# First feed-forward of a decoder layer as two stages of seven half-size block products

## The edit

The two projections are each written as a 2 x 2 block product and done with seven block products in place of eight (operands A11 to A22 of the weights, B11 to B22 of the data). For the up-projection a hidden tile of 128 columns has rows a and b of `w_in`, two halves of the 1024 input channels, and two halves of the tokens (516, in two banks of 258). Four sums of weight quarters (S1 to S4) are made by VectorE for each of the 22 tiles; four sums of data quarters (T1 to T4) are made once from the normed `x0`. VectorE combines the seven results in a tile's buffers. One up product is 4 x 3 x 2 matmuls of 258 columns, 154 products in all. The hidden tiles and their four sums (made by GpSimd, `g_sums`) are stored to DRAM and read back in the down stage, which has 7 rounds of 11 steps (`DORDER`), one step being 8 x 3 matmuls of 258 columns into 8 banks. There GpSimd makes the low parts of the inner (data) tiles (`d_low_g`) and VectorE those of the weights. The `ada` sums take two groups at a time, 15 pairs in the up stage and 2 in the down stage; each `pair_ops` is one operation on 256 columns. All 8 lead groups of `ada` products are now done ahead of the first up product. The units of the mixer's key products are 4 of 258 columns.

```diff
-W3 = T // 3
-UNITS = [(0, W3), (W3, W3), (2 * W3, W3)]
-WP = SEQ - 2 * W3
+TH = T // 2
+U = TH // 2
+NU = 4
+UNITS = [(U * n, U) for n in range(NU)]
 DFF = 2816
+NF = DFF // P
...
+DVE_G = LEAD_G + 2
+NPAIR = (NG - DVE_G) // 2
+PAIR_OPS = 2 * KT * 2
+UP_PAIRS = 14
...
+OP_OF = {1: "A11", 2: "A12", 3: "S4", 4: "A22", 5: "S1", 6: "S2", 7: "S3"}
+X_OF = {1: "B11", 2: "B21", 3: "B22", 4: "T4", 5: "T1", 6: "T2", 7: "T3"}
+X_ORDER = ["B11", "B21", "T2", "T3", "T1", "T4", "B22"]
+X_PLACE = ["T1", "T4", "B22", "T3", "B11", "T2", "B21"]
+QUARTER = {"A11": 0, "A12": 1, "A21": 2, "A22": 3}
...
+def up_products():
+    seq = [(1, 0), (1, 1), (1, 2), (2, 0), (2, 1)]
+    for b in range(NF):
+        seq += [(i, b) for i in ((6, 7, 5, 4, 3) if b < 2 else (6, 2, 7, 5, 4, 3) if b == 2 else (1, 6, 2, 7, 5, 4, 3))]
+    return seq
...
+def op_lo_on_pool(q):
+    i, b = UPS[q]
+    return i in (1, 4) or q < EARLY
...
+DORDER = [1, 2, 7, 6, 4, 5, 3]
+FRESH = (1, 7, 4, 5)
...
+DS = 6
+BANK_ORDER = [4, 5, 6, 7, 2, 3, 0, 1]
...
+def stagger(n):
+    return 9 if n < len(DORDER) - 1 else 7
...
+        def op_low(eng, q):
+            pool = op_lo_on_pool(q)
+            lo = op_lo_pool if pool else op_lo_dve
+            eng.wait_ge(*op_hi_done(q + 1))
+            eng.tensor_tensor(op_lo[q % NS][:, :], op_source(q), op_hi[q % NS][:, :].bitcast(F32), ALU.subtract).then_inc(*lo.up())
...
+        def x_part(o):
+            return x0[:, 0 if o[1] == "1" else 4:4 if o[1] == "1" else KT, 0 if o[2] == "1" else TH:TH if o[2] == "1" else T]
...
+                def g_load(q):
+                    n, j = divmod(q, FB)
+                    d_gone(sp, q)
+                    if n == 0:
+                        sp.wait_ge(*g_stored(112 * (j + 1)))
+                    sp.dma_start(dg_raw[q % DS][:, :], I["g_ops"][G_KIND.index(X_OF[DORDER[n]]), j]).then_inc(dg_in[q % DS].sem, 16)
+                    if DORDER[n] in STREAMED:
+                        sp.dma_start(dw_raw[q % DS][:, :], I["down_stream"][STREAMED[DORDER[n]], j]).then_inc(dw_in[q % DS].sem, 16)
...
+                def g_sums(b):
+                    j = b // 2
+                    pool.wait_ge(*h2_made(b + 1))
+                    if j:
+                        pool.wait_ge(*g_stored(112 * j))
+                    else:
+                        pool.wait_ge(*done("adaT", 9))
+                    pool.tensor_tensor(g_of("T1"), g_of("B12"), g_of("B11"), ALU.subtract).then_inc(*g_made.up())
+                    pool.wait_ge(*g_made.now())
+                    pool.tensor_tensor(g_of("T3"), g_of("B22"), g_of("B12"), ALU.subtract).then_inc(*g_made.up())
+                    pool.tensor_tensor(g_of("T2"), g_of("B22"), g_of("T1"), ALU.subtract).then_inc(*g_made.up())
+                    pool.wait_ge(*g_made.now())
+                    pool.tensor_tensor(g_of("T4"), g_of("T2"), g_of("B21"), ALU.subtract).then_inc(*g_made.up())
+                for t, (i, b) in enumerate(UPS):
+                    q = t + 4
+                    if EARLY <= q < NUP and op_lo_on_pool(q):
+                        op_low(pool, q)
+                    if i == 3 and b % 2:
+                        g_sums(b)
...
+                def d_low_g(q):
+                    s = q % DS
+                    pool.wait_ge(*d_hi_g(q + 1))
+                    pool.tensor_tensor(dg_lo[s][:, :], dg_raw[s][:, :], dg_hi[s][:, :].bitcast(F32), ALU.subtract).then_inc(*d_lo_g.up())
+                for q in range(ND):
+                    d_low_g(q)
...
+                def d_high(q):
+                    n, j = divmod(q, FB)
+                    if q < DS:
+                        act.wait_ge(*done("up", D_AFTER[q], NF - 1))
+                    if n == 0:
+                        act.wait_ge(*r_in[j](16))
+                    elif DORDER[n] in (7, 6, 3):
+                        act.wait_ge(*d_made(down_made(q)))
+                    elif DORDER[n] in STREAMED:
+                        act.wait_ge(*dw_in[q % DS](16 * stream_turn(q)))
+                    d_gone(act, q)
+                    act.activation(dw_hi[q % DS][:, :], d_w_source(q), ACT.Copy).then_inc(*d_hi_w.up())
+                    act.wait_ge(*dg_in[q % DS](16 * (q // DS + 1)))
+                    act.activation(dg_hi[q % DS][:, :], dg_raw[q % DS][:, :], ACT.Copy).then_inc(*d_hi_g.up())
...
+                def part_sum(kind, b):
+                    q = UP_AT[{"S1": 5, "S2": 6, "S3": 7, "S4": 3}[kind], b]
+                    op_freed(dve, q)
+                    raw, out = up_raw[b % 2], op_raw[q % NS][:, :]
+                    if kind == "S1":
+                        dve.wait_ge(*up_raw_in[b % 2](16 * (b // 2 + 1)))
+                        ins = dve.tensor_tensor(out, raw[:, QUARTER["A21"], :], raw[:, QUARTER["A22"], :], ALU.add)
+                    elif kind == "S3":
+                        ins = dve.tensor_tensor(out, raw[:, QUARTER["A11"], :], raw[:, QUARTER["A21"], :], ALU.subtract)
+                    elif kind == "S2":
+                        dve.wait_ge(*s_made(s_count("S1", b)))
+                        ins = dve.tensor_tensor(out, op_raw[UP_AT[5, b] % NS][:, :], raw[:, QUARTER["A11"], :], ALU.subtract)
+                    else:
+                        dve.wait_ge(*s_made(s_count("S2", b)))
+                        ins = dve.tensor_tensor(out, raw[:, QUARTER["A12"], :], op_raw[UP_AT[6, b] % NS][:, :], ALU.subtract)
+                    ins.then_inc(*s_made.up())
+                    assert s_made.n == s_count(kind, b)
...
+                def gathered(i, b):
+                    s, at = halves_of(s_at(b)[:, :]), up_banks(i, b)
+                    f = b % 2
+                    dve.wait_ge(*done("up", i, b))
+                    if i == 6:
+                        dve.wait_ge(*s_kept(b + 1))
+                        if b:
+                            dve.wait_ge(*h2_made(b))
+                        dve.tensor_tensor(halves_of(u2[:, :]), s, both_banks(at), ALU.add).then_inc(*u2_made.up())
+                    if i == 7:
+                        dve.tensor_tensor(s, s, both_banks(at), ALU.add).then_inc(*u3_made.up())
+                    if i == 5:
+                        dve.wait_ge(*u3_made(b + 1))
+                        if b >= 2:
+                            dve.wait_ge(*g_stored(112 * (b // 2)))
+                        dve.tensor_tensor(halves_of(hid1[:, f, TH:T]), s, both_banks(at), ALU.add).then_inc(*c22_made.up())
+                    if i == 4:
+                        dve.wait_ge(*c22_made(b + 1))
+                        dve.tensor_tensor(s, s, both_banks(at), ALU.subtract).then_inc(*c21_made.up())
+                    if i == 3:
+                        dve.tensor_tensor(halves_of(u2[:, :]), halves_of(u2[:, :]), both_banks(at), ALU.add).then_inc(*c12_made.up())
+                def hidden(i, b):
+                    f = b % 2
+                    if i == 4:
+                        dve.wait_ge(*sa_kept(b + 1))
+                        dve.wait_ge(*c21_made(b + 1))
+                        dve.tensor_tensor(hid1[:, f, 0:TH], sa_buf[f][:, :], s_at(b)[:, :], ALU.mult).then_inc(*h1_made.up())
+                    if i == 3:
+                        dve.wait_ge(*c12_silu(b + 1))
+                        dve.wait_ge(*c22_made(b + 1))
+                        dve.tensor_tensor(hid1[:, f, TH:T], hid1[:, f, TH:T], u2[:, :], ALU.mult).then_inc(*h2_made.up())
...
+                def d_low(q):
+                    s = q % DS
+                    dve.wait_ge(*d_hi_w(q + 1))
+                    dve.tensor_tensor(dw_lo[s][:, :], d_w_source(q), dw_hi[s][:, :].bitcast(F32), ALU.subtract).then_inc(*d_lo.up())
+                for t, (i, b) in enumerate(UPS):
+                    if t < GENERIC:
+                        continue
+                    gathered(i, b)
+                    for kind, f in S_STEPS.get(t, ()):
+                        part_sum(kind, f)
+                    if t + 4 < NUP:
+                        if not op_lo_on_pool(t + 4):
+                            op_low(dve, t + 4)
+                    hidden_first = i == 4
+                    ops = ADA_STEPS.get(t, [])
+                    for e in ops[:2]:
+                        pair_ops(dve, e)
+                    if hidden_first:
+                        hidden(i, b)
+                    for e in ops[2:]:
+                        pair_ops(dve, e)
+                    if i == 3:
+                        hidden(i, b)
+                    if t >= NUP - 4:
+                        d_low(t - (NUP - 4))
+                    if t in ADA_TURNS:
+                        pair_turned(*ADA_TURNS[t])
...
+                def evacuate(n):
+                    kind = DORDER[n]
+                    for pos in range(8):
+                        uu, m = divmod(pos, 4)
+                        bank = BANK_ORDER[pos]
+                        src = ps[:, bank, 0:U]
+                        dve.wait_ge(*done("dn", n, pos))
+                        if n in DOWN_TURNS:
```

(172 more changed lines are left out.)

1132 lines of the change are left out of this document (704 added, 428 removed).

## What the kernel has to compute

```python
def swiglu(h, w_in, w_out):          # w_in 1024 x 5632, w_out 2816 x 1024
    a, b = jnp.split(h @ w_in, 2, axis=-1)
    return (jax.nn.silu(a) * b) @ w_out
...
    cs = jax.nn.silu(c)
    ada = (cs @ w_ada[l] + b_ada[l]).reshape(B, N_ADA, D_MODEL)
    h = modulate(rmsnorm(x, g_ffn1[l]), sh1, sc1)
    x = x + 0.5 * gt1[:, None] * swiglu(h, w_ffn1_in[l], w_ffn1_out[l])
    h = modulate(rmsnorm(x, g_mix[l]), sh2, sc2)
    out, buf, C, n, m, v = token_mixer(h, ...)
    x = x + gt2[:, None] * out
    h = modulate(rmsnorm(x, g_ffn2[l]), sh3, sc3)
    x = x + 0.5 * gt3[:, None] * swiglu(h, w_ffn2_in[l], w_ffn2_out[l])
```

## The kernel as it stood

| | us busy | share of the span | instructions |
|---|---|---|---|
| TensorE matmul (PE) | 1341.6 | 94% | 9001 |
| TensorE weight load (PEld) | 1301.2 | 91% | 9001 |
| VectorE (DVE) | 913.8 | 64% | 1750 |
| ScalarE (ACT) | 456.5 | 32% | 651 |
| GpSimd (POOL) | 355.8 | 25% | 114 |

### Profiler output for the unedited kernel

One profiled execution on the slowest core, in us unless ns is written; L12 is line 12 of the kernel. 1 busy time (PEld: TensorE's weight loads), 2 busy tenths in 40 slices (PEclk: granted clock), 3 DMA queues, 4 the chain that ended last, 5 costly groups with the idle time before them and its releaser, 6 DMA issues.

```text
span 1432.9 us, 21591 instructions; the slowest of 8 cores (1425.7 to 1432.9 us)
## 1 busy us (share of the span) xinstructions
PE 1341.6 (94%) x9001; PEld 1301.2 (91%) x9001; DVE 913.8 (64%) x1750; ACT 456.5 (32%) x651; POOL 355.8 (25%) x114
## 2 busy tenths in 40 slices
PE   1799999999999999999999989789999999979997
PEld 1599999999999999999999979678989899869887
DVE  4734959595959585868323678744554445676775
ACT  4331111111111111121121544554352534645563
POOL 1112121212121212122222333444123031424341
PEclk9799999999999999999999999979999999989999
DMA  8624232323233232422020012313232222568761
GB/s 275 228 79 136 89 118 89 118 90 117 105 102 118 89 128 78 143 78 105 30 88 30 19 41 86 144 62 109 81 127 55 114 82 101 198 169 273 232 223 43
DMA packets 26960, 164.49 MB, mean 115 GB/s; under 512 B 3944, under 2 KB 5096, under 8 KB 8176
## 3 DMA queue, kind: packets, MB, share of 16 engines
q1 hardware_dynamic: 26864, 163.12, 34.3%
HBM read 160.37 MB, written 2.74 MB: 114 GB/s over the span
## 4 chain that ended last, share of the span: by engine, by line
PE 81%; DVE 10%; ACT 4%; issue 3%; DMA 1%; POOL 1%; SPq 0%; DVEq 0%; ACTq 0%
PE ps L1781 21%; PE ps L1782 21%; PE ps L1783 21%; PE ps L1790 5%; PE ps L1791 5%; ACT w_hi L606 2%; PE ps L1991 2%; DMA xT<-in_xT 1%; PE ps L1827 1%; DVE w_lo L612 1%; DVE kk L1472 1%; DVE norm_ring L677 1%; POOL w_lo L612 1%; DVE hx L697 1%; PE ps L1981 1%
## 5 line engine op out<-in xcount | busy, mean ns | idle before, releaser
L612 POOL TENSOR_TENSOR w_lo<-w_raw,w_hi 128x2048 fp32r<-128x2048 f32 x66 | 317.1, 4811 | 950.9 <-ACT w_hi L606 950.9
L1781 PE MATMUL ps<-hx,w_hi 128*128 128x344 f32 x1248 | 404.6, 324 | 0.0
L1782 PE MATMUL ps<-hx,w_hi 128*128 128x344 f32 x1248 | 400.8, 321 | 0.0
L1783 PE MATMUL ps<-hx,w_lo 128*128 128x344 f32 x1248 | 398.5, 319 | 0.0
L1781 PEld LDWEIGHTS ps<-hx,w_hi 128*128 128x128 f32 x1248 | 235.5, 189 | 2.5 <-issue 2.2
L1782 PEld LDWEIGHTS ps<-hx,w_hi 128*128 128x128 f32 x1248 | 235.2, 188 | 0.2
L1783 PEld LDWEIGHTS ps<-hx,w_lo 128*128 128x128 f32 x1248 | 235.3, 189 | 0.0
L606 ACT ACTIVATE w_hi<-w_raw 128x2048 fp32r<-128x2048 f32 x102 | 193.1, 1906 | 107.0 <-DMA w_raw<-in_w_stream 106.8
L1305 DVE SCALAR_TENSOR_TENSOR xT<-ps,gate,xT 128x336 f32<-128x336 f32 (+1 forms) x352 | 160.6, 483 | 72.6 <-PE ps L1783 72.5
L1781 PE MATMUL ps<-g_hi,w_hi 128*128 128x344 f32 x528 | 170.2, 322 | 0.0
L1783 PE MATMUL ps<-g_hi,w_lo 128*128 128x344 f32 x528 | 169.7, 321 | 0.0
(11 more groups left out here) (254 smaller groups left out, 2048.4 us busy)
## 6 DMA issues: line engine op xcount, KB each, us to landing
w_raw<-in_w_stream SPq DMA_DIRECT2D x102, 1024.0 KB, 6.1
ada_raw<-in_ada_stream SPq DMA_DIRECT2D x44, 1024.0 KB, 6.2
xT<-in_xT SPq DMA_DIRECT2D x8, 516.0 KB, 10.8
c<-in_c SPq DMA_DIRECT2D x4, 257.0 KB, 5.9
out_c_own<-c_out SPq DMA_DIRECT2D x4, 257.0 KB, 5.0
out_c_smp<-cs_out SPq DMA_DIRECT2D x4, 257.0 KB, 6.0
out_y<-y_sb SPq DMA_DIRECT2D x4, 136.0 KB
ln_g<-in_ln SPq DMA_DIRECT2D x1, 512.0 KB, 8.5
```

The source lines that it names most:

```text
L612: eng.tensor_tensor(w_lo[SLOT[i]][:, :], w_raw[SLOT[i]][:, :], w_hi[SLOT[i]][:, :].bitcast(F32), ALU.subtract).then_inc(*lo.up())
L1781: pe.matmul(out, sh, mh, start=(first and j == 0), stop=False)
L1782: pe.matmul(out, sh, ml, start=False, stop=False)
L1783: ins = pe.matmul(out, sl, mh, start=False, stop=(last and j == end))
```

## On the chip

The edit cost 6.7% of the run time.

The changed kernel takes 1531.24 us (median of 4 runs), the kernel before 1433.93 us beside it: a ratio of 1.0675, 95% interval 1.0654 to 1.0696, so 6.75% slower. The times are medians of all executions of a kernel, and each ratio leaves out the executions in which one die ran more than 1% longer at a lower clock, such as one of these four at 1570.39 us. The profiled execution took 1529.6 us, its slowest core spanned 1527.9 us.

The account below looks back on a forecast made before the run. It took TensorE to bound the kernel where the change acts. Its sum was 1433.6 - 90 (matmuls) + 30 (up tiles) + 7 (down evacuations) + 14 (head) + 4 (change of stages) = 1399 us; likeliest 1396, range 1366 to 1430.

Parts of the forecast that it names:

- Two terms of its sum: Up-stage tiles, about 30 us lost, and the down stage with the change of stages, 7 + 4 us lost.
- TensorE bounds the kernel before in this stretch: Where the change acts, TensorE was said to have no idle time between 80 and 752 us at full clock.
- matmul time goes with the columns: Matmuls of 344 columns take 0.159 us, of 256 columns 0.119, so one of 258 should take about 0.120.
- seven products in place of eight take about 90 us off it: On TensorE, 4752 matmuls of 344 columns (755 us) give way to 5544 of 258 (665 us): 90 us less.
- the later head costs 14 us: Before the first up product, all lead groups and four whole operand quarters come first: 14 us, simply given.
- the tiles of the up stage cost 30 us over their matmuls: 22 up tiles at 22 us each against 20.1 of TensorE: 40 us lost, about 30 after hiding behind the head.
- VectorE's own operations at 21.5 us a tile: Per up tile: pair operations 8.8 us, PSUM reads 3.5, weight operations 6.7, products 1.4, reductions about 1.1.
- its strongest way to a slower kernel: Up stage: VectorE shares badly with GpSimd, 24 us a tile, TensorE's clock falls; 86 us lost, about 1455; slower overall 0.08.
- the down stage and its beginning cost 7 + 4 us: Down stage: evacuating eight banks in a burst between rounds, perhaps 1 us each, 7 us; the change of stages 4 us.
- a step has 2.9 us of TensorE and less than 2 us of VectorE: Each down-stage step was put at 2.9 us of TensorE work and less than 2 us of VectorE work.

## Afterwards

### Why the prediction was wrong

It forecast 1396 us (1366 to 1430) and a faster kernel, from a sum that gives 1399; measured were 1531 us, 6.75% slower. Two terms of its sum failed, by about 61 us each, and 9 us more lie behind the first feed-forward, where it had put nothing.

- That TensorE bounds the kernel before in this stretch, that matmul time goes with the columns, and that seven products in place of eight take about 90 us off it: right. The 258-column matmuls start 0.120 us apart, and 5544 of them are 663 to 665 us where 4752 of 344 columns were 755 us.
- That the later head costs 14 us: right in size, though no working stood behind it. The first up matmul starts at 63.2 us, the first of the kernel before at 50.7. Of the time up to the end of the first tile's products 94.5 us are not matmul work, against 80 us lost in the whole first feed-forward before.
- That the tiles of the up stage cost 30 us over their matmuls: wrong in size, 91 us. The prediction saw the right limit, VectorE, but not what fills it. It put VectorE's own operations at 21.5 us a tile and took 22; undisturbed they are about 19 us. It had priced nine weight operations at a quarter of the mean of 2.99 us that 2048 columns took before, a mean raised by seven of 36 operations that met GpSimd (the median was 2.29). And it put the time held by GpSimd at nothing, where it is 3.7 us a tile: a 512-column operation takes 0.60 us of VectorE's time when undisturbed and 1.7 us when it meets GpSimd. The first error hid part of the second. A tile took 24.0 us against 20.1 of matmuls. The prediction had named just this as its strongest way to a slower kernel, VectorE sharing badly with GpSimd and 24 us a tile, at a total of 1455 us; that case was the real one here.
- That the down stage and its beginning cost 7 + 4 us, since a step has 2.9 us of TensorE and less than 2 us of VectorE: wrong, 72 us. The 7 us, one for each burst of evacuations, are what rounds without other trouble show (32.6 us for 31.6 of matmuls in the fifth). The rest failed in kind: it compared busy times and missed order. The change of stages costs 10 us and not 4, as GpSimd makes four sums before the first low part and TensorE stands for 9.7 us. The first three rounds lose 14 us. The fourth loses 19: VectorE makes the sum of weights, ScalarE its high part, VectorE the low part, with nothing made further ahead, and GpSimd's low part of the inner tile holds VectorE for 1.1 us, in all 4.28 us a step. Its VectorE work was also put too low, 2.4 us a step with the pair operations and 3.5 with the time held. The last round loses 27 us, with one stop of 18.45 us, while the next norm is made on the same engines. The granted clock falls in such stops (0.88 over 850 to 900 us).

The main cause of the slower kernel is VectorE: the change took about 90 us from TensorE and made VectorE, held up by GpSimd, the engine that sets the pace. In the up stage VectorE is busy 94 to 98% of the time and TensorE 89 to 90%. With the pair operations of the `ada` sums cut from 256 to 8 columns and all else as in the changed kernel, it took 1469.0 us, 62 us less, and TensorE was busy for 296 of 300 us on the best core. With all low parts moved from GpSimd to VectorE, more work for VectorE, the kernel took 1505.4 us, 26 us less. With GpSimd's up-stage operations cut to 8 columns, a tile fell from 23.8 to 21.7 us on the best core though VectorE's own work was unchanged, but only from 24.0 to 22.8 us on the median core, and the kernel took 1509.4 us: VectorE then waited for stores of the hidden tiles to DRAM (23.3 us on the slowest core) and four cores ran a stretch at a clock of 0.80. With both cut a tile was 20.6 us on the best core, TensorE's own time. With the weight sums made two steps ahead the down stage fell from 293 to 282 us, almost all of it in its fourth round; with that, the moved low parts and the thin pair operations together the ratio to the kernel before was 1.0066 (1.0033 to 1.0099). That last kernel leaves out most of the `ada` sums, so it is not a faster version but a measure of the cause.

Shown by runs are the limit in the up stage, the time held by GpSimd, and the chain in the fourth round. The losses at the change of stages and in the last round (about 37 us together) are read from the timeline alone, and no run removed them: moving the low parts to VectorE turned the first into a stop of 8.79 us in the first round, and the last round kept a stop of 15.5 us or more in every run. The 9 us behind the down stage are open.

### What to carry to other kernels

Trading matmuls for sums of operands pays only while the engine that makes the sums has the time: here the 90 us of matmuls were bought with weight sums, combinations and low parts on an engine that was already busy for 453.5 of 672 us. Before moving work to GpSimd, look at whether VectorE's operations beside it read two operands from SBUF: a 0.60 us subtraction moved off VectorE cost it 1.1 us each time they met. For a stage with operands made on the fly, write down the chain of one step through the engines, not only their busy times, and look at what each engine does in order before the operand. Making the sums two steps ahead took the fourth round from 4.28 to 3.48 us a step and did nothing for the last one, where ScalarE waited for the norm first. In a mean of durations look for two populations: a minimum of 2.28 and a median of 2.29 us under a mean of 2.99 was the sign, in the kernel before, that GpSimd holds VectorE.

### What the runs showed that was not expected

- How GpSimd holds VectorE can be read from the durations of single lines: 677/680/1791 ns (minimum, median, maximum) with both inputs in SBUF, 676/684/693 ns with one in PSUM, on the same engine in the same stage.
- The kernel with GpSimd's up-stage operations on 8 columns showed little more than a third of its expected gain in the total (22 of 59 us). In that run cores 2, 3, 6 and 7 had a mean granted clock of 0.79 to 0.80, between TensorE's two levels of 1.2 and 2.4 GHz, over 120 to 220 us with TensorE 92 to 96% busy, the other four 0.97 to 0.98. On core 3 matmuls of 258 columns then start 0.133 us apart, 11% more than 0.120, where a clock of 0.80 would make it 25%. In the changed kernel's profiled run all eight cores had 0.97, in the kernel before 1.00, in that stretch.
